# Hybrid encoder layers on 8 cores: the order of gates, output matrices and weight roundings in two stages

## The chip, the cores and the metric

The kernel runs on 8 cores of one Trainium2 chip. Each core computes 128 of the 1024 output rows and shares nothing with the others while it runs, so every core does the same work on other data. The metric is the device time of the slowest core, in microseconds.

Each core has TensorE (PE, matrix products, from SBUF into PSUM), VectorE (DVE), ScalarE (ACT), GpSimd (POOL) and SyncE (SP, which only issues DMAs here). They run their own instruction lists and wait for each other by semaphores. PSUM has 8 banks of 512 columns here: three pairs (`wide0` to `wide2`) and two single ones (`bank0`, `bank1`).

## The reference

Two residual layers over 16 meta tokens and 1024 frames, width 1024:

```python
def _even_layer(h, ...):
    z = _rmsnorm(h, norm_g) @ w_in
    q, k, v, g_sb, u, g_ssm = jnp.split(z, [...], axis=-1)
    y_sb = _stick_breaking(q, k, v).reshape(bsz, L, SB_WIDTH) * jax.nn.silu(g_sb)
    y = jax.nn.gelu(_s5_scan(u, log_dt, a_re, a_im, b_re, b_im, c_re, c_im, d_skip))
    y = y * jax.nn.sigmoid(y @ w_glu + b_glu)
    y_ssm = y * jax.nn.silu(g_ssm)
    return jnp.concatenate([y_sb, y_ssm], axis=-1) @ w_out

def _odd_layer(h, ...):
    z = _rmsnorm(h, norm_g) @ w_in
    q, k, v, gate = jnp.split(z, [...], axis=-1)
    o = _swa_with_sinks(q, k, v, sinks)         # sliding-window attention, 16 heads
    return (o * jax.nn.silu(gate)) @ w_out
```

`_s5_scan` is a diagonal complex recurrence h = A h + B u in 32 groups of 16 channels, with y = Re(C h) + D u.

## The kernel before

**Weights in two parts.** Every weight tile (128 columns of a projection, 1024 deep) is loaded by DMA, rounded by ScalarE (`round_tile`, L215, the high part), and VectorE or GpSimd makes the remainder (`rest_tile`, L222, the low part). TensorE needs both (`wait_tile`) and does three products per block (`tile_product`, L236; in the odd layer `row_product`, L1805). A tile's load waits until the low part of the tile that had its place before is done.

**The input stage** (`input_stage`, up to 124 us) makes from the even layer's input: the S5 input `u`; eight gate tiles, `gs0` to `gs3` (S5) and `gb0` to `gb3` (attention); and the S5's matrices and chunk states. TensorE's order is written out: u products, gs0 to gs3, then for i = 0 to 3: the product gb i, and the transposes w1 2i and w1 2i+1 (L669, the S5 input matrices turned); then v 0 to v 15 (L715, chunk states, products of `w1` with `u`) and z 0 to z 3 (L727, products with the output matrices). Every one of these takes the next of the 8 PSUM banks, and waits until its reader has emptied what stood there 8 places before: w1 5 follows gb0 in its bank, w1 7 follows gb1, v 2 follows gb2, v 5 follows gb3; v 3, 4, 6 and 7 follow w1 4, 5, 6 and 7.

VectorE empties the gates: `scale_gate` (`tt` at L736) multiplies by the inverse root into `mix`. Between the gates it does the low part of the tile four further on (`rest_tile`; after gb0 that of v0, after gb1 that of v1), `scale_u` (u times the inverse root), `keep_inputs`, and `turn_outputs(lo, 2)`, which makes two of the eight output matrices in `ca` from powers and C, by six operations of 512 columns. z 0 waits for all of them (`ca_ready`). Behind them on VectorE come the copy of u (L937), `prepare_radius` and the diagonal; the stage's last operation, an addition to what ScalarE copied out of z, waits for z 3.

ScalarE empties w1 (L646), v (L652) and z (L661, L662), rounds v0 before the silu (L643) of gb0 and v1 before that of gb1. Its list follows TensorE's, but gb 3 stands behind w1 7. A barrier of all engines ends the stage.

**The odd layer's end** (`odd_stage`). Attention works in four pieces, 0 to 3; `weigh(n)` makes the outputs of piece n, `apply_gates(n)` (L2221, VectorE) multiplies them by their gates into `mix1`, `round_mix(half)` (L2038, ScalarE) and `mix_rest(half)` (L2226, VectorE) split two pieces in high and low parts. The output projection has eight weight tiles `oo0` to `oo7` in four pairs: `begin_out(i)` does pair i with the first half of `mix1` and adds the residual (L1929), `end_out(i)` the second half, and ScalarE or VectorE copies the bank out (L2064, L2257) for the store. A begin waits for its two tiles' low parts.

Of the kernel before, what the change touches and what calls it, by code (L numbers as in the profile page):

```python
# [76 lines left out]
TILE = {n: i for i, n in enumerate(TILES)}  # L77
# [132 lines left out]
def round_tile(m, act, i):  # L210

    if m.split_prev[i] is not None:
        act.wait_ge(*m.tile_end[m.split_prev[i]])
    wait_tile_loaded(m, act, i)
    act.activation(m.split[m.split_of[i]][0], m.stage[m.stage_of[i]], ACT.Copy).then_inc(m.w_hi, 1)  # L215
# [158 lines left out]
def input_stage(nc, m, a, area):  # L374
# [72 lines left out]
    with nc.Block() as block:  # L447
# [77 lines left out]
        def _(act):  # L525
# [95 lines left out]
            act.activation(m.ca[:, 1, :, 0], craw[:, 1], ACT.Copy, scale=-1.0).then_inc(c_copied, 1)  # L621

            done = ring.emptied["act"]
            act_order = [key for key in order if key != ("gb", 3)]
            act_order.insert(act_order.index(("w1", 7)) + 1, ("gb", 3))
            for key in act_order:
                n = index[key]
                if key[0] == "ms":
# [103 lines left out]
        def _(dve):  # L732
# [160 lines left out]
            def turn_outputs(lo, n):  # L893
                pr, pi = (pw[:, lo:lo + n, r] for r in range(2))
                turn(m.ca, lo, n, pr, pi, [m.ca[:, r, :, 0] for r in range(2)], t_out, (ALU.add, ALU.subtract))
# [9 lines left out]
            def scale_u(part, lo, hi):  # L905
                dve.wait_ge(u_moved[part], 16 * TC)
                dve.wait_ge(factors, 4)
                ring.wait_emptied(dve, index["ms", 2])
                tt(m.uj[:, lo:hi], m.uj[:, lo:hi], bc(rinv_j, 1, hi - lo), ALU.mult).then_inc(u_scaled, 1)
# [11 lines left out]
            for i, key in enumerate(gates):  # L921
                rest = TILE["gs0"] + 4 + i
                scale_gate(key)
                if rest <= TILE["v1"]:
                    rest_tile(m, dve, rest)
                if i == 1:
                    dve.wait_ge(c_copied, 2)
                if i == 3:
                    scale_u(0, 0, 8 * NU)
                elif i == 5:  # L930
                    scale_u(1, 8 * NU, G)
                    keep_inputs()
                if i % 2:
                    turn_outputs(i, 2)
            dve.nop().then_inc(ca_ready, 1)
            dve.wait_ge(u_scaled, 2)
            dve.tensor_copy(m.uq, m.uj[:, :, NCH - NYC:NCH]).then_inc(uq_done, 1)  # L937
# [704 lines left out]
def odd_stage(nc, m, a, area):  # L1642
    NI = NH1 // HG
    NPR = 4
# [128 lines left out]
    with nc.Block() as block:  # L1773
# [10 lines left out]
        def _(pe):  # L1784
# [136 lines left out]
            def begin_out(i):  # L1921

                wait_pair("oo", i)
                pe.wait_ge(exped, HG * NI)
                pe.wait_ge(m1_lo_done, 1)
                out = outs.bank(i)
                row_product(pair_out(out), "oo", i, m1hi, m1lo, slice(0, OWN), range(HG), True)
                for s in range(2):
                    nc.tensor.matmul(out[:, P * s:P * s + P], h1[:, 2 * i + s, OC], m.ident, start=False, stop=False,  # L1929
                                     skip_group_check=True)  # L1930
# [27 lines left out]
            weigh(3)  # L1958
            begin_out(1)
            begin_out(2)  # L1960
            begin_out(3)
            for i in range(NPR):
                end_out(i)

        @block.scalar
        def _(act):
# [68 lines left out]
            def round_mix(half):  # L2035
                act.wait_ge(gated, 2 * half + 2)
                hs = slice(HG * half, HG * half + HG)
                act.activation(m1hi[:, hs], mix1[:, hs], ACT.Copy).then_inc(m1_hi_done, 1)  # L2038
# [17 lines left out]
            pair_round(act, "oo", 2)  # L2056
            gates.wait_filled(act, gate_index["og", 1])
            round_tile(m, act, TILE["oo6"])
            round_mix(1)
            round_tile(m, act, TILE["oo7"])  # L2060
            for i in range(NPR):
                if outs.by[i] == "act":
                    outs.wait_filled(act, i)
# [29 lines left out]
        def _(dve):  # L2093
# [153 lines left out]
            split_probs(3)  # L2247
            rest_to(TILE["oo3"])
            apply_gates(2)
            rest_to(TILE["oo5"])  # L2250
            apply_gates(3)
            mix_rest(1)
            rest_to(TILE["oo7"])
            for i in range(NPR):
# [75 lines left out]
```

## Time and profile before

| | us |
|---|---|
| median of 3 runs | 438.13 (438.08 to 438.24) |
| the profiled execution | 437.95 |
| its span, slowest core (core 0) | 436.2 |
| spans of the 8 cores | 433.6 to 436.2 |
| PE busy in it | 391.0 (90%) |
| DVE busy | 303.3 (70%) |
| ACT busy | 212.4 (49%) |

A profile shows one execution. The span runs from the first to the last instruction of the core; the execution's time has 1.75 us more. In time rows the columns are start, duration, engine, line and operation with what it writes and reads; in square brackets stands how long the engine had been idle and what released it.

### The profile page before, as it was taken

Reading aid. Unit: us, or ns where it says so; the run is one execution under the profiler, and the core shown is the slowest. Engines: PE = TensorE matmul, PEld = TensorE weight load, DVE = VectorE, ACT = ScalarE, POOL = GpSimd, SP = SyncE. Lnnn points to the kernel's source line nnn. Section 1 sums busy time; section 2 is a strip of 40 time slices with the busy share of each in tenths; the row PEclk is TensorE's granted clock in tenths of the full one; section 3 lists DMA queues with packets and bytes.
Section 4 is the critical chain, followed back from the end, with each engine's and each line's share of the span. In section 5 each row is a group of like instructions: output and inputs, shape, how many; then the busy total and the mean of one; then the engine's idle time right before and its main releaser. Section 6 shows DMA issues by size and latency. Waiting matters only on the chain. (4 is left out here: it accounts for less than half of the span.)

```text
span 436.2 us, 8029 instructions; the slowest of 8 cores (433.6 to 436.2 us)
## 1 busy us (share of the span) xinstructions
PE 391.0 (90%) x3185; PEld 359.4 (82%) x3185; DVE 303.3 (70%) x674; ACT 212.4 (49%) x411; POOL 60.5 (14%) x57
## 2 busy tenths in 40 slices
PE   0799999955979999999999999999997998989777
PEld 0799999945979999999997797566797998979566
DVE  7775697999469999434441055899956667959981
ACT  4768744443640310424422145687745567746840
POOL 1000030300330050024620100221200440000000
PEclk9999999967989999999999999799998999889999
DMA  7999479740046330013200006082300566952201
GB/s 186 329 334 323 138 208 106 202 147 2 2 46 68 95 97 2 2 48 98 98 0 2 2 0 193 1 247 76 98 2 2 151 186 203 283 192 98 96 2 48
DMA packets 16853, 48.08 MB, mean 110 GB/s; under 512 B 5504, under 2 KB 6016, under 8 KB 16672
## 3 DMA queue, kind: packets, MB, share of 16 engines
q1 hardware_dynamic: 15472, 43.24, 33.4%
q0 software_dynamic: 768, 2.16, 4.1%
q10 hardware_dynamic: 576, 2.16, 1.4%
q8 instruction: 25, 0.41, 0.4%
q14 instruction: 12, 0.10, 0.1%
HBM read 43.69 MB, written 2.69 MB: 106 GB/s over the span
## 5 line engine op out<-in xcount | busy, mean ns | idle before, releaser
L236 PE MATMUL wide<-x_hi,w_hi_a 128*128 128x352 f32 (+1 forms) x224 | 72.0, 322 | 13.2 <-DVE w_lo_a L222 13.2
L236 PE MATMUL wide<-x_hi,w_lo_a 128*128 128x352 f32 (+1 forms) x224 | 70.3, 314 | 0.0
L236 PE MATMUL wide<-x_lo,w_hi_a 128*128 128x352 f32 (+1 forms) x224 | 70.2, 314 | 0.0
L236 PEld LDWEIGHTS wide<-x_hi,w_hi_a 128*128 128x128 f32 x224 | 44.0, 196 | 13.6 <-issue 13.5
L222 POOL TENSOR_TENSOR w_lo_a<-w_raw,w_hi_a 128x1024 fp32r<-128x1024 f32 x13 | 32.8, 2532 | 120.3 <-ACT w_hi_a L215 120.3
L236 PEld LDWEIGHTS wide<-x_lo,w_hi_a 128*128 128x128 f32 x224 | 44.2, 197 | 0.0
L236 PEld LDWEIGHTS wide<-x_hi,w_lo_a 128*128 128x128 f32 x224 | 43.8, 196 | 0.0
L1071 PE MATMUL wide<-w_hi_a,x_hi 128*128 128x256 f32 (+1 forms) x104 | 30.2, 290 | 3.2 <-PEq L447 2.5
L215 ACT ACTIVATE w_hi_a<-w_raw 128x1024 fp32r<-128x1024 f32 x25 | 26.1, 1053 | 12.9 <-DMA w_raw<-w_even 7.1
L1071 PE MATMUL wide<-w_lo_a,x_hi 128*128 128x256 f32 (+1 forms) x104 | 30.1, 289 | 0.0
L1071 PE MATMUL wide<-w_hi_a,x_lo 128*128 128x256 f32 (+1 forms) x104 | 29.8, 287 | 0.0
L1188 DVE TENSOR_TENSOR k_or_s<-wide,inverse_root 128x352 f32<-128x352 f32 x10 | 5.1, 523 | 32.3 <-PE wide L236 32.3
L1588 DVE TENSOR_TENSOR_SCAN stick<-stick,zero 128x896 f32<-128x896 f32 (+2 forms) x12 | 25.7, 2142 | 0.0
L1409 PE MATMUL wide<-k_or_s,ca 128*128 128x512 f32 (+2 forms) x48 | 23.9, 622 | 0.0
L1071 PEld LDWEIGHTS wide<-w_hi_a,x_hi 128*128 128x128 f32 (+1 forms) x104 | 19.6, 189 | 3.7 <-issue 2.7
L1071 PEld LDWEIGHTS wide<-w_hi_a,x_lo 128*128 128x128 f32 (+1 forms) x104 | 19.8, 191 | 0.1
L236 PE MATMUL bank<-x_hi,w_hi_a 128*128 128x352 f32 (+1 forms) x64 | 19.9, 310 | 0.0
L1156 ACT ACTIVATE squares<-k_or_s 128x352 f32<-128x352 f32 x12 | 5.9, 494 | 28.7 <-DVE k_or_s L1188 28.6
L222 DVE TENSOR_TENSOR w_lo_b<-x_ring,w_hi_b 128x1024 fp32r<-128x1024 f32 x16 | 19.2, 1218 | 0.7 <-ACT w_hi_b L215 0.7
L1071 PEld LDWEIGHTS wide<-w_lo_a,x_hi 128*128 128x128 f32 (+1 forms) x104 | 19.6, 189 | 0.0
L236 PE MATMUL bank<-x_hi,w_lo_a 128*128 128x352 f32 (+1 forms) x64 | 19.5, 304 | 0.0
L236 PE MATMUL bank<-x_lo,w_hi_a 128*128 128x352 f32 (+1 forms) x64 | 19.4, 304 | 0.0
(394 smaller groups left out, 1088.9 us busy)
## 6 DMA issues: line engine op xcount, KB each, us to landing
w_raw<-w_even SPq DMA_DIRECT2D x20, 512.0 KB, 5.2
x_ring<-w_odd SPq DMA_DIRECT2D x12, 512.0 KB, 5.2
ca<-x_rows SPq DMA_DIRECT2D x8, 512.0 KB, 10.5
w_raw<-w_odd SPq DMA_DIRECT2D x6, 512.0 KB, 5.1
x_ring<-wo_odd SPq DMA_DIRECT2D x5, 512.0 KB, 4.5
x_ring<-x_cols SPq DMA_DIRECT2D x3, 704.0 KB, 10.0
k_or_s<-x_cols SPq DMA_DIRECT2D x3, 704.0 KB, 14.2
x_ring<-w_even SPq DMA_DIRECT2D x4, 512.0 KB, 9.4
```

The lines of the kernel that those rows point to most:

```text
L215: act.activation(m.split[m.split_of[i]][0], m.stage[m.stage_of[i]], ACT.Copy).then_inc(m.w_hi, 1)
L222: eng.tensor_tensor(lo, m.stage[m.stage_of[i]], hi.bitcast(F32), ALU.subtract).then_inc(lo_done(m, i)[0], 1)
L236: ins = nc.tensor.matmul(out, w[:, k], x[:, k, cols], start=(k == 0 and n == 0), stop=(k == KD - 1 and n == 2))
L1071: last = nc.tensor.matmul(out, x[:, k, cols], w[:, 0:2, k, :], start=(k == 0 and j == 0), stop=(k == KD - 1 and j == 2))
L1156: act.activation(squares[u % 2][:, 0:w], dst, ACT.Square).then_inc(squared, 1)
L1188: return dve.tensor_tensor(o, x, y, op)
L1409: nc.tensor.matmul(z[:, c], qd[:, i, :], m.kT[:, i // 3, c], start=True, stop=True, skip_group_check=True)
L1588: return dve.tensor_tensor_scan(back, back, zero.broadcast_to((P, n)), first, ALU.mult, ALU.add)
```

## The change

Three orders are changed, and no operation is added or taken away.

- VectorE in the input stage: output matrices 3 and 4 come after gb0 (with v0's low part) and not before it; 5 to 8 come after gb3 and not around gb2 and gb3. ScalarE there: each pair of w1 copies comes before the rounding and the silu that stood ahead of it.
- ScalarE at the end: oo7 is rounded before the second half of the mix. VectorE there: apply_gates(3) between the low parts of oo4 and oo5, mix_rest(1) behind oo5.
- TensorE at the end: end_out(0) before begin_out(3).

```diff
@@ input_stage, ScalarE
-            act_order = [key for key in order if key != ("gb", 3)]
-            act_order.insert(act_order.index(("w1", 7)) + 1, ("gb", 3))
+            act_order = [key for key in order if key[0] != "gb"]
+            for i in range(4):
+                act_order.insert(act_order.index(("w1", 2 * i + 1)) + 1, ("gb", i))
@@ input_stage, VectorE
-                if i == 3:
+                if i == 1:
+                    turn_outputs(1, 2)
+                elif i == 3:
                     scale_u(0, 0, 8 * NU)
+                elif i == 4:
+                    turn_outputs(3, 2)
                 elif i == 5:
                     scale_u(1, 8 * NU, G)
                     keep_inputs()
-                if i % 2:
-                    turn_outputs(i, 2)
+            turn_outputs(5, 2)
+            turn_outputs(7, 2)
@@ odd_stage, TensorE
             begin_out(2)
+            end_out(0)
             begin_out(3)
-            for i in range(NPR):
+            for i in range(1, NPR):
                 end_out(i)
@@ odd_stage, ScalarE
             round_tile(m, act, TILE["oo6"])
+            round_tile(m, act, TILE["oo7"])
             round_mix(1)
-            round_tile(m, act, TILE["oo7"])
@@ odd_stage, VectorE
             apply_gates(2)
+            rest_to(TILE["oo4"])
+            apply_gates(3)
             rest_to(TILE["oo5"])
-            apply_gates(3)
             mix_rest(1)
```

VectorE in the input stage, from scale_u(0) on. In these rows `ca` and its neighbours are an output matrix pair, `mix<-` is a gate's scaling (wide1 is gb0, bank0 gb1, wide0 gb2, wide2 gb3), `w_lo_a` a low part. Before:

```order
L736 TENSOR_TENSOR v_or_u<-v_or_u,s_query 128x3168
L736 TENSOR_TENSOR ca<-ca,a_powers 128x16x32
L736 TENSOR_TENSOR qT<-ca,a_powers 128x512
L736 TENSOR_TENSOR ca<-ca,a_powers 128x16x32
L736 TENSOR_TENSOR s_query<-ca,a_powers 128x512
L736 TENSOR_TENSOR ca<-ca,qT 128x16x32
L736 TENSOR_TENSOR ca<-ca,s_query 128x16x32
L736 TENSOR_TENSOR mix<-wide1,inverse_root 128x208
L222 TENSOR_TENSOR w_lo_a<-w_raw,w_hi_a 128x1024
L736 TENSOR_TENSOR mix<-bank0,inverse_root 128x208
```

After:

```order
L737 TENSOR_TENSOR v_or_u<-v_or_u,s_query 128x3168
L737 TENSOR_TENSOR mix<-wide1,inverse_root 128x208
L222 TENSOR_TENSOR w_lo_a<-w_raw,w_hi_a 128x1024
L737 TENSOR_TENSOR ca<-ca,a_powers 128x16x32
L737 TENSOR_TENSOR qT<-ca,a_powers 128x512
L737 TENSOR_TENSOR ca<-ca,a_powers 128x16x32
L737 TENSOR_TENSOR s_query<-ca,a_powers 128x512
L737 TENSOR_TENSOR ca<-ca,qT 128x16x32
L737 TENSOR_TENSOR ca<-ca,s_query 128x16x32
L737 TENSOR_TENSOR mix<-bank0,inverse_root 128x208
```

The scaling of gb0 and v0's low part moved ahead of a pair of matrices; further on the scalings of gb2 and gb3 move ahead of another in the same way.

VectorE at the end of the odd layer, from the gating of piece 2 (`mix1<-mix1,bank0`) and piece 3 (`bank1`) to the last low parts (`w_lo_a` oo4 and oo5, `split_x1` oo6 and oo7). Before:

```order
L2221 TENSOR_TENSOR mix1<-mix1,bank0 64x512
L222 TENSOR_TENSOR w_lo_a<-x_ring,w_hi_a 128x1024
L222 TENSOR_TENSOR w_lo_a<-w_raw,w_hi_a 128x1024
L2221 TENSOR_TENSOR mix1<-mix1,bank1 64x512
L2226 TENSOR_TENSOR mix1_lo<-mix1,mix1_hi 128x512
L222 TENSOR_TENSOR split_x1<-w_raw,split_x1 128x1024
L222 TENSOR_TENSOR split_x1<-x_ring,split_x1 128x1024
```

After:

```order
L2227 TENSOR_TENSOR mix1<-mix1,bank0 64x512
L222 TENSOR_TENSOR w_lo_a<-x_ring,w_hi_a 128x1024
L2227 TENSOR_TENSOR mix1<-mix1,bank1 64x512
L222 TENSOR_TENSOR w_lo_a<-w_raw,w_hi_a 128x1024
L2232 TENSOR_TENSOR mix1_lo<-mix1,mix1_hi 128x512
L222 TENSOR_TENSOR split_x1<-w_raw,split_x1 128x1024
L222 TENSOR_TENSOR split_x1<-x_ring,split_x1 128x1024
```

Only the gating of piece 3 and oo5's low part changed places.

## Rows read from the trace of the kernel before

**Rows 1.** The table of cores: span and mean granted TensorE clock

```profile
core 0: 436.2 us, clock 0.961
```

**Rows 2.** Waits of 76 to 125 us, core 0: total, times, longest

```profile
PE wide L669 <- DVE mix L736: 5.4, 1, 5.4
PE wide L715 <- DVE mix L736: 4.8, 1, 4.8
```

**Rows 3.** TensorE in time in the input stage, core 0

```profile
93.56 1.09 PE L669 MATMUL wide<-ident,k_or_s 128*128 128x128 f32 x4 [5.41 <-DVE mix L736]
...
105.54 4.70 PE L715 MATMUL wide<-v_or_u,x_ring 128*64 128x132 f32 x40 [4.79 <-DVE mix L736]
...
114.58 0.38 PE L727 MATMUL bank<-ca,s_rows 128*48 128x128 f32 x2
```

**Rows 4.** VectorE in time in the input stage, core 0

```profile
89.18 0.68 DVE L736 TENSOR_TENSOR ca<-ca,a_powers 128x512 f32<-128x512 f32 x1
...
93.04 0.38 DVE L736 TENSOR_TENSOR mix<-wide,inverse_root 128x208 f32<-128x208 f32 x1
...
95.77 1.23 DVE L222 TENSOR_TENSOR w_lo_a<-w_raw,w_hi_a 128x1024 fp32r<-128x1024 f32 x1 [0.94 <-ACT w_hi_a L215]
96.92 1.25 DVE L736 TENSOR_TENSOR v_or_u<-v_or_u,s_query 128x1056 f32<-128x1056 f32 x1
...
101.16 0.69 DVE L736 TENSOR_TENSOR ca<-ca,a_powers 128x512 f32<-128x512 f32 x1
...
105.02 0.66 DVE L736 TENSOR_TENSOR mix<-wide,inverse_root 128x208 f32<-128x208 f32 x2
...
109.56 0.60 DVE L937 COPY u_query<-v_or_u 128x832 f32<-128x832 f32 x1
...
123.06 0.68 DVE L736 TENSOR_TENSOR v_or_u<-v_or_u,s_rows 16x512 f32<-16x512 f32 x1 [7.92 <-ACT v_or_u L662]
```

**Rows 5.** ScalarE in time, the rounding of v0, core 0

```profile
89.68 1.06 ACT L215 ACTIVATE w_hi_a<-w_raw 128x1024 fp32r<-128x1024 f32 x1 [4.57 <-DMA w_raw<-w_even]
```

**Rows 6.** Stretches: length, busy PE, PEld, DVE, ACT, POOL, granted clock, DMA, GB/s

```profile
105.50:107.50 2.00, 1.96 (x18) 1.87 (x20) 2.00 (x5) 2.00 (x5) 0.00 (x0) 0.50 0.00 0
...
110.00:112.00 2.00, 2.00 (x30) 2.00 (x28) 1.79 (x14) 1.12 (x3) 0.00 (x0) 0.73 0.00 0
...
124.20:130.00 5.80, 5.80 (x36) 5.80 (x37) 5.73 (x4) 2.26 (x3) 3.50 (x2) 0.71 0.72 74
```

**Rows 7.** SyncE's weight loads (L201) over the whole span

```profile
DMA to landing us min/median/max: 3.9/5.1/15.4
```

**Rows 8.** GpSimd and VectorE side by side in the key stage

```profile
124.01 0.87 POOL L1036 MEMSET s_query<- 128x928 f32 x1 [5.64 <-POOLq L447]
...
153.03 4.75 POOL L222 TENSOR_TENSOR w_lo_a<-w_raw,w_hi_a 128x1024 fp32r<-128x1024 f32 x2 [23.66 <-ACT w_hi_a L215]
```

```profile
124.05 1.99 DVE L1188 TENSOR_TENSOR s_rows<-k_or_s,a_powers 128x848 f32<-128x848 f32 x2 [0.31 <-PEq L447]
...
153.19 4.63 DVE L1188 TENSOR_TENSOR s_rows<-k_or_s,a_powers 128x16 f32<-128x16 f32 x2
```

**Rows 9.** VectorE and ScalarE in time at the end, core 0

```profile
420.09 1.21 DVE L222 TENSOR_TENSOR w_lo_a<-w_raw,w_hi_a 128x1024 fp32r<-128x1024 f32 x1
...
424.46 1.22 DVE L222 TENSOR_TENSOR split_x<-x_ring,split_x 128x1024 fp32r<-128x1024 f32 x1
...
433.55 0.42 DVE L2257 COPY rows<-wide 128x256 f32<-128x256 f32 x1 [2.41 <-PE wide L1805]
```

```profile
417.19 1.04 ACT L215 ACTIVATE split_x<-w_raw 128x1024 fp32r<-128x1024 f32 x1
```

**Rows 10.** TensorE in time at the end, core 0

```profile
419.33 0.40 PE L1897 MATMUL bank<-split_mix,v_hi 80*64 80x512 f32 x1
...
425.78 0.47 PE L1805 MATMUL wide<-split_x,mix_hi 128*128 128x256 f32 x2 [2.28 <-DVE split_x L222]
...
427.62 0.36 PE L1805 MATMUL wide<-w_hi_b,mix_hi 128*128 128x256 f32 x1
```

## What the change does to the time, predicted before it was run

> **What bounds the kernel now.** I began with the table of cores: core 0 ends last at 436.2 us, so all the sums below are made on core 0 [rows 1]. The diff touches two stretches, the second half of the input stage (76 to 124 us) and the last 20 us, so I read each by its waits and then by the time rows of each engine.
>
> In the input stage the list of waits has TensorE standing twice, 5.4 and 4.8 us, both for VectorE writing `mix`, which is the scaling of a gate [rows 2]. The rows of TensorE show where. It finishes w1 4 at 88.15 (93.56 less 5.41) and starts w1 5 at 93.56; then, after v 1, it stands until 105.54, when v 2 starts [rows 3]. Both are waits for a PSUM bank in the ring of eight: w1 5 reuses the bank of gb0, v 2 that of gb2. Both products had long been made, gb2's ahead of w1 4 in TensorE's own order. The late one is VectorE, which computes output matrices between the gates: 89.18 to 93.04, then gb0 is scaled; 101.16 to 105.02, then gb2 [rows 4]. After 105.54 TensorE runs v 2 to v 15, then z from 114.58, and ScalarE's last copy of z frees VectorE's last addition at 123.06 [rows 3, 4]. VectorE had waited 7.92 us for it. So the end of the stage hangs on TensorE's chain v, z, and VectorE has slack only after its last output matrix (109.56). The next stage begins after a barrier on every engine, so what is gained by 123.06 moves all the rest rigidly.
>
> At the end, TensorE stands 2.28 us before begin_out(3), at 425.78, for VectorE's low part of the weight tile oo7, which ran 424.46 to 425.68; from 427.62 it runs the four end_outs, and the last copy starts at 433.55 [rows 9, 10].
>
> **Input stage, step by step.** Up to the end of scale_u(0) at 89.18 nothing is moved, as output matrices 1 and 2 keep their place.
>
> - gb0 is scaled at 89.18 in place of 93.04. TensorE followed that scaling by 0.52 (93.04 to 93.56), so w1 5 starts at 89.7: its gap shrinks from 5.4 to 1.5 us. This gives nothing by itself, since v 2 is held by gb2.
> - The added wait: the low part of v0 now stands ahead of output matrices 3 and 4, and ScalarE rounds v0 only at 89.68, when its load lands, for 1.06 us [rows 5]. VectorE waits from 89.5 to 90.76. Queued behind it are all later gates. Price 1.26 us. The old wait for v1's rounding (0.94 in the row at 95.77) falls away, since that comes at 96 now.
> - From 90.76: the low part 1.15, the two matrices 3.86 (89.18 to 93.04), scaling gb1 0.35, low part of v1 1.15, scale_u(1) and the kept inputs 4.24 (96.92 to 101.16) [rows 4]. Sum 10.75, so gb2 is scaled at 101.5 in place of 105.02 and v 2 starts at 102.0 in place of 105.54. **Gain 3.5 us.** It is the 3.86 of the matrices taken from in front of gb2, less the net 0.33 of waiting.
> - Matrices 5 to 8 now follow both gates: both scalings with one pair of matrices take 4.54 (105.02 to 109.56), the other pair 3.86, so they end at 101.5 + 8.4 = 109.9, against 109.56 before [rows 4]. z needs them. If v keeps its length (9.04 us from 105.54 to 114.58), z starts at 111.05, 1.1 us after they are there, so they are covered; were v shorter by more than that, they would be the bound.
> - ScalarE: copies of w1 now stand ahead of each silu. The copies of w1 4 and 5 are done by 97.6, behind silu gb1 at 96.5; w1 6 and 7 follow silu gb2, from about 102.3 to 103.4. The banks of w1 4 to 7 are needed by v 3, 4, 6 and 7, from 102.9 on, one per 0.9 us, so nobody waits. Cost nothing; without that cover it would be at most the two copies, 1.1 us.
> - After the matrices VectorE still has the copy of u, the powers and the diagonal before it must meet z. They took 109.56 to 115.14 (123.06 less the wait of 7.92) and would end at 115.5, while z's last copy would end at 119.5. Covered.
>
> How long v takes hangs on TensorE's clock. At 105.5 the granted clock was 0.50, the level of 1.2 GHz, and it came back to 2.4 GHz at about 111 (mean 0.73 in 110 to 112) [rows 6]. Five products took 4.70 us at the low level [rows 3]. TensorE had stood for 4.79 us before that; in the new order it stands about 4 us before v 2, and 2.7 us before w1 7. So I take the same slow start and the same 9.04 us. The bounds: all at 2.4 GHz, half of 0.94 for each of 14, 6.6 us, which would make the matrices the bound, z at 110.1, 0.95 more gained; all at 1.2 GHz 13.2 us, 4.1 lost, leaving a loss of 0.6 in this stage.
>
> The Trainium skill, "TensorE: Matmul & The Clock Gate", section "What's actually happening", says that the array is throttled by default and that activity releases the throttle. By that rule v 2 must start slow, as its gap of 4 us stays, and the 431.8 of the first rival below loses its chance against 432.7. The trace agrees in one place, the 0.50 at 105.5 behind the gap of 4.79 [rows 3, 6].
>
> GpSimd clears w3 once v 15 is done; before this lay at 114.86 to 118.4, behind VectorE's small powers, and now it falls over them. The nearest rows point both ways: VectorE took 4.63 us for two products of 16 columns, which began 0.16 after GpSimd's subtractions and ended with them; under the memset at 124.01 two products of 848 columns took 1.99, about 1.2 ns a column each, so with nothing on top of their own time [rows 8]. I take nothing, as the memset is the same operation. The upper bound is the memset's 3.5 us: then VectorE is ready at 119.0, still 0.5 ahead of z.
>
> The Trainium skill, "GPSIMD Engine Reference", section "Specifications", says that GpSimd shares its SBUF interfaces with VectorE and that instructions with two SBUF inputs contend. By it the upper bound would hold, and the sum would be the same.
>
> **The last 20 us.** VectorE did oo4, oo5, apply_gates(3), mix_rest(1), oo6, oo7. Now apply_gates(3) comes before oo5: it starts at 420.09, where oo5 did [rows 9], since the last product of weigh(3) ended at 419.73 [rows 10]. ScalarE, which rounded oo6 from 417.19 for 1.04 [rows 9], has oo7 done by 419.3 and rounds the mix during oo5's low part, so mix_rest doesn't wait for it. oo5 moves back by the 0.6 of the gate, to 420.7 to 421.9; mix_rest(1) takes 0.6 more and oo6 and oo7 1.13 each, with 0.1 at the end, which is 424.8 (0.9 earlier).
>
> TensorE: begin_out(2), which waits for oo5, starts at 422.0 in place of 421.4, 0.6 lost. A begin_out takes 1.84 (425.78 to 427.62), so end_out(0) fills 423.85 to 425.26 (an end_out takes 1.41, a quarter of what lies between 427.62 and the last filling at 433.5, less 0.25 of drain) [rows 10]. oo7 was ready at 424.9, so begin_out(3) starts at 425.3 with no wait and ends at 427.1. Three end_outs and the drain: 431.6 in place of 433.53. **Gain 1.9 us**: the wait of 2.28 gone with the 0.25 of drain ahead of it, and 0.6 new. What is late next is TensorE itself. Copies and stores keep their distance, since the last three banks still fill 1.41 apart. The bounds of this term are nothing (were begin_out(3) still last, the wait merely moved) and those 2.5.
>
> **The sum.** 436.2 - 3.5 - 1.9 = 430.8 us of span. The profiled execution took 437.95, 1.75 more than its span, so 432.55; the median of the runs, 438.13, is 0.18 above it, so 432.7 us.
>
> **Rivals.**
> 1. v runs at the full clock for most of its length. For it: TensorE's gap at 88 shrinks. Against: the gap ahead of v 2 does not. Then the matrices at 109.9 hold z: 431.8. With GpSimd's memset stretching VectorE's chain to 119.0, against z's copies at 118.5, it would be 432.3.
> 2. The clock falls in one more stretch than now. Each stage has such stretches: from 124.2 the mean was 0.71 over 5.8 us, that is 3.4 us at half speed and 1.7 us lost [rows 6]. Any move of the later gaps can add one, in a stretch where TensorE is the bound: 434.4. One less gives 431.0. For it: v and the first products sit right behind gaps; against: a rigid shift moves gap and work alike.
> 3. v at the low clock throughout: 438.13 + 0.6 - 1.9 = 436.8. It would need a clock that stays low under full work for 13 us, where the rows show a return after 5.6.
> 4. The last orders gain nothing: 434.6. This is the case in which the change doesn't do what it says there. Against it is that oo7's low part has nothing in front of it but work that has been counted.
> 5. **Slower.** VectorE's new wait stands on one load, v0's. Before, its low part had 2.6 us of cover behind the matrices; now every later microsecond of landing goes straight to gb2 and v 2. It landed about 5.2 us after its issue; the slowest such load of this kernel took 15.4 [rows 7]. From 5.4 us more than now (10.6 in all) the kernel is slower than before, and at 15.4 it is 438.13 + 10.2 - 5.4 = 442.9. Against: its issue and what shares the DMA queues then are not moved.
>
> **Chances.** Forecast 0.58; rival 1 0.13; rival 2 0.14 for one more and 0.04 for one less; rival 3 0.02; rival 4 0.05; rival 5 0.04. The range 431.0 to 434.6 takes in the forecast with rivals 1, 2 and 4, 0.94 by these cases, and no less will do, as the clock can take either end. About 0.2% (0.9 us) is what a measurement can tell from no change. Faster: all but rival 5, 0.96; of rival 5's 0.04, whose landing can be anything above, same 0.01 and slower 0.03.
>
> **What would show it.** In the new profile: scaling of gb0 near 89.2 and of gb2 near 101.5; a wait of about 1.2 us of VectorE for ScalarE's w_hi_a ahead of v0's low part; v 2 at 102.0; the last output matrix at 109.9 and z at 111, not waiting for VectorE; the last addition of the stage at 119.5. At the end, counted from the final store: no wait before begin_out(3), 0.6 us before begin_out(2). The prediction fails if v 2 does not start 3.5 us earlier, if the clock's low stretches differ in number, or if z is found waiting for the matrices.

## The result, and the profile after

The changed kernel took 433.17 us (median of 433.00, 433.17 and 433.72) against 438.19 for the kernel before (438.08 to 438.73, four runs beside it). The ratio is 0.9886, with an interval of 0.9867 to 0.9905, so the change gained 5.0 us by the medians and 4.2 to 5.8 by the interval. Forecast were 432.7 us and a gain of 5.4. (In some executions of either kernel two to four cores show a mean granted clock of 0.86 to 0.94 and the whole takes about 448 us or more, 449.45 in one of the changed kernel's four; these are left out everywhere, so that below a kernel can have one time only or no ratio, and expectations that give the changed kernel 433.4 or 433.5 us or a gain of 4.7 go by a median that still held that one.)

The profiled execution took 433.17. Its table of cores, which answers to [rows 1]:

```profile
core 0: 430.9 us, clock 0.964
core 1: 428.8 us, clock 0.968
core 2: 431.4 us, clock 0.964
...
core 7: 431.2 us, clock 0.964
```

Core 2 is the slowest, and I read it against core 0 of before. The two suit each other: VectorE starts scale_u(0), behind which its changed order begins, at 85.80 on the one and at 85.81 on the other, so that times of the two can be compared directly up to the end of the stage. Waits of 84 to 122 us, core 2, as [rows 2]:

```profile
DVE v_or_u L737 <- ACT v_or_u L663: 4.1, 1, 4.1
...
PE wide L716 <- DVE mix L737: 3.4, 1, 3.4
PE bank L670 <- DVE mix L737: 3.3, 1, 3.3
...
DVE w_lo_a L222 <- ACT w_hi_a L215: 1.7, 1, 1.7
```

TensorE in time, as [rows 3]; the numbers are the start, the duration, and in brackets the idle time ahead with what ended it:

```profile
89.68 0.63 PE L670 MATMUL wide<-ident,k_or_s 128*128 128x128 f32 x4 [1.54 <-DVE mix L737]
...
102.39 4.69 PE L716 MATMUL wide<-v_or_u,x_ring 128*64 128x132 f32 x40 [3.43 <-DVE mix L737]
...
111.44 0.38 PE L728 MATMUL bank<-ca,s_rows 128*48 128x128 f32 x2
```

VectorE in time, as [rows 4], and under it ScalarE's rounding of v0, as [rows 5]:

```profile
85.80 3.45 DVE L737 TENSOR_TENSOR v_or_u<-v_or_u,s_query 128x3168 f32<-128x3168 f32 x1
89.17 0.37 DVE L737 TENSOR_TENSOR mix<-wide,inverse_root 128x208 f32<-128x208 f32 x1
91.21 1.23 DVE L222 TENSOR_TENSOR w_lo_a<-w_raw,w_hi_a 128x1024 fp32r<-128x1024 f32 x1 [1.67 <-ACT w_hi_a L215]
92.35 0.68 DVE L737 TENSOR_TENSOR ca<-ca,a_powers 128x512 f32<-128x512 f32 x1
...
96.20 0.38 DVE L737 TENSOR_TENSOR mix<-bank,inverse_root 128x208 f32<-128x208 f32 x1
...
101.87 0.66 DVE L737 TENSOR_TENSOR mix<-wide,inverse_root 128x208 f32<-128x208 f32 x2
...
110.27 0.59 DVE L942 COPY u_query<-v_or_u 128x832 f32<-128x832 f32 x1
...
119.93 0.68 DVE L737 TENSOR_TENSOR v_or_u<-v_or_u,s_rows 16x512 f32<-16x512 f32 x1 [4.07 <-ACT v_or_u L663]
```

```profile
90.11 1.06 ACT L215 ACTIVATE w_hi_a<-w_raw 128x1024 fp32r<-128x1024 f32 x1 [4.05 <-DMA w_raw<-w_even]
```

The gate gb0 is scaled at 89.17, then VectorE waits 1.67 us for v0's rounding; gb2 is scaled at 101.87 where it was 105.02, and v 2 starts at 102.39 where it was 105.54. That is 3.15 us (3.5 forecast). From there to the last addition nothing has changed in length: v takes 9.05 us (9.04), and from z's start to the addition pass 8.49, as before (114.58 to 123.06). The clock took as much of v as before on this core: its stretches, as [rows 6], show the low level of 1.2 GHz from v 2 up to 108 and full speed behind it.

```profile
106.00:108.00 2.00, 2.00 (x22) 2.00 (x21) 1.97 (x4) 0.78 (x3) 0.00 (x0) 0.50 0.03 8
108.00:110.00 2.00, 2.00 (x39) 2.00 (x37) 1.97 (x4) 1.66 (x5) 0.00 (x0) 1.00 0.00 0
```

The end, VectorE and TensorE in time on core 2, as [rows 9, 10]:

```profile
415.24 0.67 DVE L2227 TENSOR_TENSOR mix<-mix,bank 64x512 f32<-64x512 f32 x1
415.84 1.21 DVE L222 TENSOR_TENSOR w_lo_a<-x_ring,w_hi_a 128x1024 fp32r<-128x1024 f32 x1
417.08 0.68 DVE L2227 TENSOR_TENSOR mix<-mix,bank 64x512 f32<-64x512 f32 x1
417.80 1.23 DVE L222 TENSOR_TENSOR w_lo_a<-w_raw,w_hi_a 128x1024 fp32r<-128x1024 f32 x1
418.94 0.69 DVE L2232 TENSOR_TENSOR mix_lo<-mix,mix_hi 128x512 fp32r<-128x512 f32 x1
...
420.68 1.22 DVE L222 TENSOR_TENSOR split_x<-x_ring,split_x 128x1024 fp32r<-128x1024 f32 x1
...
428.76 0.42 DVE L2264 COPY rows<-wide 128x256 f32<-128x256 f32 x1 [2.41 <-PE wide L1810]
```

```profile
419.12 0.36 PE L1810 MATMUL wide<-w_hi_a,mix_hi 128*128 128x256 f32 x1 [0.65 <-DVE w_lo_a L222]
...
422.48 0.40 PE L1810 MATMUL wide<-split_x,mix_hi 128*128 128x256 f32 x2
```

The wait of 2.28 us ahead of begin_out(3) is gone: the row at 422.48 has no bracket. A short one, 0.65, stands ahead of begin_out(2), for oo5.

The profile of either kernel can be cut into stretches at four of its events, on every core. The table is worked out from the start times of the rows of VectorE and TensorE (us; "other" is scale_u(0)'s start and what lies between the stage and the end):

| | slowest core before (0) | slowest core after (2) | all cores before | all cores after |
|---|---|---|---|---|
| start of scale_u(0) | 85.81 | 85.80 | 84.5 to 85.8 | 84.5 to 86.1 |
| to v 2 | 19.73 | 16.59 | 19.73 | 14.83 to 16.59 |
| v 2 to z | 9.04 | 9.05 | 8.37 to 9.06 | 7.99 to 9.24 |
| z to the last addition | 8.48 | 8.49 | 8.49 | 8.49 |
| to apply_gates(2) | 295.30 | 295.31 | 294.7 to 295.5 | 295.2 to 295.5 |
| to the last copy | 15.19 | 13.52 | 15.2 | 13.5 to 14.0 |
| to the end | 2.65 | 2.64 | 2.6 to 2.7 | 2.6 to 3.0 |

The whole gain of 4.8 us between the two spans is in two lines, 3.14 and 1.67.

### The profile page after: what moved, and what is told of

Same layout as the page of the kernel before. It is cut to its first block and busy times, and to the rows that moved or that the text cites. A ratio compares the mean times of both kernels' runs of the same rounds, so it can differ in the third digit from the quotient of the medians.

```text
span 431.4 us, 8029 instructions; the slowest of 8 cores (428.7 to 431.4 us)
## 1 busy us (share of the span) xinstructions
PE 389.8 (90%) x3185; PEld 358.1 (83%) x3185; DVE 302.3 (70%) x674; ACT 212.4 (49%) x411; POOL 60.6 (14%) x57
## 5 line engine op out<-in xcount | busy, mean ns | idle before, releaser
L236 PEld LDWEIGHTS wide<-x_hi,w_hi_a 128*128 128x128 f32 x224 | 43.3, 193 | 13.5 <-issue 13.4
L1076 PEld LDWEIGHTS wide<-w_lo_a,x_hi 128*128 128x128 f32 (+1 forms) x104 | 19.7, 189 | 0.0
```

What stands on the lines that cost most here:

```text
L236: ins = nc.tensor.matmul(out, w[:, k], x[:, k, cols], start=(k == 0 and n == 0), stop=(k == KD - 1 and n == 2))
L1076: last = nc.tensor.matmul(out, x[:, k, cols], w[:, 0:2, k, :], start=(k == 0 and j == 0), stop=(k == KD - 1 and j == 2))
```

## The experiments

The theory is that of the forecast: two separate gains that add up, the first one given back in part to VectorE's wait for v0's rounding, which stands on the load. The rivals that remain after the profile are these: that one of the gains hides behind the other, that ScalarE's new order brings something by itself, that GpSimd's clearing costs something, and that the wait is not what holds v 2.

**One half alone.** The first kernel has the input stage's edits and the end of before; the second has the end's edits and the input stage of before.

The input half alone, e1, against the changed kernel:

```diff
-            end_out(0)
             begin_out(3)
-            for i in range(1, NPR):
+            for i in range(NPR):
...
-            round_tile(m, act, TILE["oo7"])
             round_mix(1)
+            round_tile(m, act, TILE["oo7"])
...
-            rest_to(TILE["oo4"])
-            apply_gates(3)
             rest_to(TILE["oo5"])
+            apply_gates(3)
```

> The changed order of the input stage alone, the end as before. My theory: the gain of the change is two independent terms, since a barrier stands between them. Counted from scale_u(0) on, v 2 starts 3.1 to 3.5 us earlier than before on the cores where VectorE waits for v0's rounding (16.3 us after it, 19.7 before), so about 435.0 us. Rival, that most of the gain of 4.7 us comes from this stage and the end gave little: 433.9. Rival, that the input stage gave little: 437.

Measured: 434.88 us (433.42 to 435.25), ratio 0.992 [0.9896, 0.9944]. To v 2 the cores take 14.83 to 17.14 us, at the end 15.2 on six of them.

The end alone, e2, against the changed kernel:

```diff
-            act_order = [key for key in order if key[0] != "gb"]
-            for i in range(4):
-                act_order.insert(act_order.index(("w1", 2 * i + 1)) + 1, ("gb", i))
+            act_order = [key for key in order if key != ("gb", 3)]
+            act_order.insert(act_order.index(("w1", 7)) + 1, ("gb", 3))
...
-                if i == 1:
-                    turn_outputs(1, 2)
-                elif i == 3:
+                if i == 3:
                     scale_u(0, 0, 8 * NU)
-                elif i == 4:
-                    turn_outputs(3, 2)
                 elif i == 5:
                     scale_u(1, 8 * NU, G)
                     keep_inputs()
-            turn_outputs(5, 2)
-            turn_outputs(7, 2)
+                if i % 2:
+                    turn_outputs(i, 2)
```

> The changed orders of the odd layer's end alone, the input stage as before. My theory: the stretch from the gating of piece 2 to the last copy falls from 15.2 to 13.5 us, so about 436.5 us, and this with the run of the input stage alone adds up to the gain of the whole change within 0.5 us. Rival, that it gives the 1.9 of the prediction: 436.3 with 13.3 us in that stretch. Rival, that it gives nothing by itself: 438.2.

Measured: 436.2 us (435.84 to 436.41), ratio 0.9955 [0.9939, 0.9971]. To v 2 19.7 us on every core, at the end 13.5 on five and 13.95 on three.

By the medians (438.09 before, on this chip) the halves gain 3.2 and 1.9, in sum 5.1, where the whole change gained 5.0. The gains are separate and add up; neither hides the other.

**The wait for v0.** Output matrices 3 and 4 are put between the scaling of gb0 and v0's low part, so that they stand once more where the load has time to land. gb1 and all behind it keep their place.

e3, against the changed kernel:

```diff
                 scale_gate(key)
+                if i == 4:
+                    turn_outputs(3, 2)
                 if rest <= TILE["v1"]:
                     rest_tile(m, dve, rest)
...
-                elif i == 4:
-                    turn_outputs(3, 2)
                 elif i == 5:
```

> The changed kernel with v0's low part behind the third and fourth output matrices, so that VectorE no longer waits for v0's load. My theory: this wait (0.9 to 1.7 us, up to 1.7 on the slowest cores) is the part of the input stage's term that came out smaller than predicted, and every later us of that load goes to v 2. v 2 starts 15.0 us after scale_u(0) on all cores alike, and the kernel takes 432.0 us. Rival: z is held by the last output matrix anyway, and v only becomes longer: 433.4, as the changed kernel.

Measured: 430.96 us (430.12 to 431.22), ratio 0.9834 [0.9817, 0.9851], faster than the changed kernel, whose interval begins at 0.9867. VectorE in time on its slowest core (3), whose scale_u(0) starts at 85.80 too:

```profile
89.17 0.37 DVE L737 TENSOR_TENSOR mix<-wide,inverse_root 128x208 f32<-128x208 f32 x1
89.45 0.68 DVE L737 TENSOR_TENSOR ca<-ca,a_powers 128x512 f32<-128x512 f32 x1
...
93.31 1.22 DVE L222 TENSOR_TENSOR w_lo_a<-w_raw,w_hi_a 128x1024 fp32r<-128x1024 f32 x1
...
100.11 0.66 DVE L737 TENSOR_TENSOR mix<-wide,inverse_root 128x208 f32<-128x208 f32 x2
```

The low part at 93.31 has no wait, and gb2 is scaled at 100.11, 1.76 earlier than in the changed kernel (101.87). From scale_u(0) to v 2 it is 14.82 or 14.83 us on all eight cores. In the changed kernel the same stretch is 14.83 on core 1, where VectorE didn't wait, and on the others 14.83 plus their wait plus 0.09 (core 2: 14.83 + 1.67 + 0.09 = 16.59). So the wait for v0 costs its own length, and it is the only thing that makes the cores differ there. It is not all that parts the two times: between the slowest cores of the two profiled executions (429.3 and 431.4 us) v 2 gives 1.76, and a v of 7.99 in place of 9.05 gives 1.06, of which 0.7 is lost again behind the stage. What e3 owes to the shorter v isn't shown to be its order's doing, as three of its cores took 9.1 to 9.2.

**The wait lengthened.** ScalarE rounds v0 behind its copies of w1 2 and 3, so that VectorE always waits for it.

e9, against the changed kernel:

```diff
-                    if TILE["gs0"] + 4 + (i if g else i + 4) <= TILE["v1"]:
+                    if TILE["gs0"] + 4 + (i if g else i + 4) <= TILE["v1"] and key != ("gb", 0):
...
+                    if key[1] == 3:
+                        round_tile(m, act, TILE["v0"])
```

> The changed kernel with ScalarE rounding v0 behind the copies of w1 2 and 3 and not ahead of the silu of gb0, which puts it about 1 us later where the load has landed early. My theory: each microsecond by which v0's high part is late goes to v 2. On every core v 2 starts 14.8 us after scale_u(0) plus VectorE's wait for ScalarE's w_hi_a, and no core has less than 0.5 us of that wait; the cores lie at 15.5 to 18. Rival: VectorE's time is not the sum, and v 2 stays at 14.8 to 16.6 as in the changed kernel, whatever the wait.

Measured: one execution, 433.15 us. The wait on core 3, and gb2's scaling:

```profile
91.82 1.23 DVE L222 TENSOR_TENSOR w_lo_a<-w_raw,w_hi_a 128x1024 fp32r<-128x1024 f32 x1 [2.36 <-ACT w_hi_a L215]
...
102.48 0.66 DVE L739 TENSOR_TENSOR mix<-wide,inverse_root 128x208 f32<-128x208 f32 x2
```

To v 2 it is 17.28 us on all eight cores: 14.83 + 2.36 + 0.09. The expectation had the cores between 15.5 and 18. The spread between them goes away, as the wait is now on ScalarE's own work and not on a landing. The slope of one from wait to v 2, read off the changed kernel's cores, is confirmed at a wait that was set by hand. The time of the whole is no slower than the changed kernel's, because v was short on these cores (7.9 to 8.25 us against 9.05), which this one execution can't tell from chance.

**VectorE's order alone, ScalarE's order alone.** Both have the end of before; the first has only the edit of VectorE in the input stage, the second only that of ScalarE.

VectorE alone, e5, against e1:

```diff
-            act_order = [key for key in order if key[0] != "gb"]
-            for i in range(4):
-                act_order.insert(act_order.index(("w1", 2 * i + 1)) + 1, ("gb", i))
+            act_order = [key for key in order if key != ("gb", 3)]
+            act_order.insert(act_order.index(("w1", 7)) + 1, ("gb", 3))
```

> Of the input stage only VectorE's order is changed; ScalarE keeps the copies of w1 behind the silus, and the end is as before. My theory: VectorE's order carries the gain, ScalarE's is cover. gb3 then waits for w1 0's copy, which stands behind v0's rounding (about 91.5 in place of 86), so TensorE stands some 1.5 us more before gb3, but v 2 is held by gb2 as it is; from v 3 on the copies of w1 4 to 7 come a little late, at most 1 us. 434.9 to 435.8 us. Rival, that ScalarE's order is half of the gain: 436.5.

ScalarE alone, e6, against e1:

```diff
-                if i == 1:
-                    turn_outputs(1, 2)
-                elif i == 3:
+                if i == 3:
...
-                elif i == 4:
-                    turn_outputs(3, 2)
...
-            turn_outputs(5, 2)
-            turn_outputs(7, 2)
+                if i % 2:
+                    turn_outputs(i, 2)
```

> Of the input stage only ScalarE's order is changed; VectorE's and the end are as before. My theory: v 2 starts 19.7 us after scale_u(0), as before, since it is held by VectorE's scaling of gb2, and v 3 follows it without ScalarE's copy between them; 437.5 to 438.2 us. Rival: a gain of 1 us or more from copies that free banks earlier.

Measured: 434.87 us (434.12 to 435.47), ratio 0.9911 [0.988, 0.9942] for VectorE's order alone, which is that of the whole input half (0.992); and 438.78 in one execution for ScalarE's alone, with 19.73 us to v 2 on all cores, as before. So the whole gain of the input stage is VectorE's. ScalarE's order only covers: without it TensorE waits once more, ahead of the gate gb3, in the list of waits of core 0 in the first of the two kernels:

```profile
PE wide L236 <- ACT x_ring L646: 1.1, 1, 1.1
```

This wait lies in the time in which TensorE would stand for gb2 anyway (its wait there is 3.6 us on that core), so it costs nothing here.

**GpSimd's clearing.** The third thing that the forecast left between two bounds, nothing and 3.5 us.

e8, against the changed kernel:

```diff
-            pool.memset(m.w3, 0.0)
```

> The changed kernel without GpSimd's clearing of w3, so the matrices of the S5 outputs keep old values in places and the output isn't the reference's. My theory: the clearing stops VectorE's small copy and scaling for up to 3.5 us on some cores of the changed kernel, and costs nothing because VectorE then still comes 0.2 us ahead of z. Without it no such stop is found on any core, VectorE waits 3.8 to 4.3 us before the stage's last addition on all of them, and the stretch from the start of z to that addition stays 8.49 us. Rival: the stretch gets shorter than 8.49 on the cores that were stopped.

Measured: one execution, 434.26 us; from z to the last addition 8.49 on all cores, as with the clearing, and VectorE waits there 3.0 to 4.3 us (3.8 to 4.3 expected). That the whole is no faster has nothing to do with the clearing: its slowest core waited 2.38 us for v0's rounding. In the changed kernel the clearing did reach the upper bound on three cores, though. GpSimd and VectorE in time on its core 0:

```profile
110.53 3.51 POOL L522 MEMSET x_ring<- 128x4096 f32 x1 [25.44 <-PE bank L716]
```

```profile
110.28 0.17 DVE L737 TENSOR_TENSOR scratch<-scratch 128x16 f32<-128x16 f32 x1
110.49 3.58 DVE L792 TENSOR_SCALAR scratch<-scratch 128x16 f32<-128x16 f32 x1
110.58 3.51 DVE L794 COPY a_powers<-a_powers 128x32 f32<-128x32 f32 x1
114.12 0.26 DVE L737 TENSOR_TENSOR scratch<-a_powers 128x16 f32<-128x16 f32 x2
...
118.73 0.68 DVE L737 TENSOR_TENSOR v_or_u<-v_or_u,s_rows 16x512 f32<-16x512 f32 x1 [0.33 <-ACT v_or_u L663]
```

A scaling of 16 columns and a copy of 32 begin around the clearing's start and end with it, at 114.07 and 114.09, against 114.04. On core 4 of the kernel without the clearing the same two take 0.17 us:

```profile
108.84 0.17 DVE L791 TENSOR_SCALAR scratch<-scratch 128x16 f32<-128x16 f32 x1
108.92 0.17 DVE L793 COPY a_powers<-a_powers 128x32 f32<-128x32 f32 x1
```

VectorE is then only 0.33 us ahead of z (0.34 and 0.19 on cores 3 and 5), where on the other cores of the changed kernel it is 3.8 to 4.3 ahead. There the clearing starts when the scaling and the copy are over, and the two-input products under it run at their own pace, as on core 2:

```profile
111.73 3.51 POOL L522 MEMSET x_ring<- 128x4096 f32 x1 [27.24 <-PE bank L716]
```

```profile
111.36 0.17 DVE L794 COPY a_powers<-a_powers 128x32 f32<-128x32 f32 x1
...
111.75 0.17 DVE L800 SCALAR_TENSOR_TENSOR a_powers<-a_powers 128x16 f32<-128x16 f32 x1
...
112.16 0.26 DVE L737 TENSOR_TENSOR scratch<-a_powers 128x16 f32<-128x16 f32 x2
```

The cost stayed covered on all cores of that execution, by 0.2 us on the tightest. This is luck of the start, not a property of the order. e7 below has the same input stage, and on its core 2 the clearing began 0.07 us behind the copy of u, which then took 4.03 us in place of 0.59:

```profile
107.71 4.03 DVE L942 COPY u_query<-v_or_u 128x832 f32<-128x832 f32 x1
107.78 3.51 POOL L522 MEMSET x_ring<- 128x4096 f32 x1 [24.50 <-PE bank L716]
```

ScalarE's first copy of z stood 3.63 us for that copy, and from z to the last addition it was 9.03 us, so that the clearing cost 0.54 there; the core wasn't the slowest.

The Trainium skill, "GPSIMD Engine Reference", section "Specifications", has GpSimd and VectorE share SBUF interfaces, with contention for VectorE's instructions in a 2-port perf mode and for those with two SBUF inputs. The forecast drew on the second kind alone. Under this memset it does not come out: the two-input operations ran at their own pace, and a copy and a scaling were held for up to 3.58 us. Whether these two ran in a 2-port mode no row here shows.

**The gates ahead of all the matrices.** gb0 to gb2 directly behind scale_u(0), then matrices 3 and 4 and v0's low part.

e4, against the changed kernel:

```diff
-            gates = [("gs", i) for i in range(4)] + [("gb", i) for i in range(4)]
...
+            scale_u(0, 0, 8 * NU)
+            for i in range(3):
+                scale_gate(("gb", i))
+            turn_outputs(3, 2)
+            rest_tile(m, dve, TILE["v0"])
+            scale_gate(("gb", 3))
+            rest_tile(m, dve, TILE["v1"])
+            scale_u(1, 8 * NU, G)
+            keep_inputs()
             turn_outputs(5, 2)
             turn_outputs(7, 2)
```

> The changed kernel with gb0, gb1 and gb2 scaled one after the other right behind scale_u(0), then matrices 3 and 4, v0's low part, gb3, and the rest as in the change. My theory: TensorE's waits for gb1 and gb2 are gone, v 0 to v 7 run early, v 8 waits for ScalarE's copy of v 0, which waits for the kept inputs, and from then on the last output matrix bounds z: it starts about 23.0 us after scale_u(0), against 25.0 to 25.6 in the changed kernel, so 431.2 us. If GpSimd's clearing of w3 falls on VectorE's small copies, the stage's last addition may be late by up to 1 us, 432.2. Rival, that z follows v 15 and v stays slow at the low clock, starting later than the matrices: 432.5 and z waiting for nothing of VectorE.

Measured: 431.77 us (431.23 to 432.41), ratio 0.986 [0.9841, 0.988]. v is now out of the way early, and z waits for the output matrices: it starts 22.7 us after scale_u(0)'s start on every core, against 22.7 to 24.0 in e3. The slowest cores of the two profiled executions differ by little more than the start of scale_u(0) (86.04 against 85.80; 31.21 and 31.31 from there to the last addition). So the order gains nothing over e3, and the 0.8 us between the medians, with overlapping intervals, are not explained.

**The low parts of v last of all.** The same, and both low parts go behind the last matrix, where VectorE has nothing to do but small operations.

e11, against e4:

```diff
-            rest_tile(m, dve, TILE["v0"])
             scale_gate(("gb", 3))
-            rest_tile(m, dve, TILE["v1"])
...
             turn_outputs(7, 2)
             dve.nop().then_inc(ca_ready, 1)
+            rest_tile(m, dve, TILE["v0"])
+            rest_tile(m, dve, TILE["v1"])
```

> The gates scaled first, the low parts of v0 and v1 behind the last output matrix, and the copy of u ahead of matrices 7 and 8, so that it isn't caught by GpSimd's clearing of w3. My theory: with v0's load out of VectorE's way and 2.3 us less ahead of the last matrix, z starts about 20.5 us after scale_u(0) if the matrices bound it, and the stage's last addition comes 8.5 us later, 29.0 after scale_u(0), against 31.2 with the gates first and 32.4 to 34.1 in the change. About 429.5 us. Rival: v 8 to v 15, which wait for ScalarE's first copy of v and may run at the low clock, end later than the matrices: 30 to 31 us and 430.5 to 431.5. Rival, that VectorE's powers, now behind two more operations, come after z: 30 us.

Measured: 431.08 us (430.57 to 431.25), without a ratio, and 1.6 above the expected 429.5. z starts 20.95 us after scale_u(0)'s start (20.5 expected), but takes 9.9 to 10.16 us to the last addition on all cores, where nearly all cores of the other kernels take 8.49. The time falls where the first rival had it, but not by its reason, as v ended well ahead of the matrices. TensorE in time on core 0, and its stretches:

```profile
105.33 0.63 PE L728 MATMUL bank<-ca,s_rows 128*48 128x128 f32 x2 [3.96 <-issue]
105.75 0.63 PE L728 MATMUL bank<-ca,uT 128*48 128x128 f32 x2
...
108.54 0.38 PE L728 MATMUL wide<-ca,s_rows 128*48 128x128 f32 x2
```

```profile
98.00:101.00 3.00, 3.00 (x58) 3.00 (x56) 2.93 (x6) 3.00 (x12) 0.00 (x0) 1.00 0.02 5
105.40:108.20 2.80, 2.80 (x14) 2.68 (x15) 2.73 (x7) 0.00 (x0) 0.00 (x0) 0.50 0.22 66
108.60:112.00 3.40, 3.40 (x33) 3.40 (x32) 2.92 (x24) 2.35 (x4) 0.00 (x0) 1.00 0.17 65
```

v ran at full clock; then TensorE stood 3.96 us for the output matrices, and z's first seven rows (two products each) ran at 1.2 GHz, 0.43 us from start to start, where behind them it is 0.22. That is the 1.5 us. In e4, core 3 has such a gap (3.47) and 10.16 us, and core 0 a gap of 1.98, a granted clock of 1.00 behind it and 8.49. An earlier v bought a longer gap, and the gap was paid in z.

**The end without VectorE's part.** The changed kernel with the old order of VectorE at the end, and the new ones of TensorE and ScalarE.

e7, against the changed kernel:

```diff
-            rest_to(TILE["oo4"])
-            apply_gates(3)
             rest_to(TILE["oo5"])
+            apply_gates(3)
```

> The changed kernel with VectorE's old order at the end (oo5 ahead of the gating of piece 3), TensorE's and ScalarE's changed. My theory: begin_out(2) waits for nothing, end_out(0) hardly, but oo7's low part is ready only 0.6 to 0.7 us after end_out(0) is done, so the stretch from the gating of piece 2 to the last copy takes 13.9 us in place of 13.5 and the kernel 433.7. Rival, that the 0.65 us wait before begin_out(2) is a pure loss of the change: 432.9 and 12.9 us.

Measured: 433.76 us (432.94 to 434.11), ratio 0.988 [0.9844, 0.9916]. The end takes 13.78 to 13.81 us, 0.3 more than with all three edits (13.50 to 13.52). Of the end's 1.67 us, 1.4 are thus TensorE's and ScalarE's: end_out(0) fills the time in which oo7 isn't ready, and oo7 has no rounding to wait for. VectorE's 0.3 is not safe: of the 56 cores of the profiled executions with all three edits (the changed kernel, e2, e3, e4, e8, e9, e11), 31 have an end of 13.5 us, 19 one of 13.8 to 14.0 and six one of 15.4, in the mean 13.86, while e7's eight all have 13.8. So this edit is not shown to gain anything on the average.

**The change once more**, on the chip of the last series.

> The changed kernel itself, on the chip and in the call of the last run of this list, so that they can be compared. Theory: 433.5 us, as before, with cores between 14.8 and 17.9 us from scale_u(0) to v 2.

Measured: 432.15 and 433.1 us, the first 0.85 below the lowest of the three above, and no ratio. From scale_u(0) to v 2 its cores take 14.8 to 17.0 us (14.8 to 17.9 expected).

## Why the prediction was right, and where its terms were off

The forecast of 432.7 us was 0.47 below the median. The direction and both mechanisms of the sum were as forecast, and two terms were mis-sized. Two reasons did not hold, those for the clock in v and for GpSimd's clearing, and there the number was right by luck.

- **TensorE's gap at 88.** Forecast: w1 5 at 89.7, its gap 1.5. Measured 89.68 and 1.54. That it gives nothing by itself is seen in the 3.4 us for which TensorE still stood ahead of v 2.
- **The added wait, too small.** Forecast 1.26 us, measured 1.67 on the slowest core and 0 to 1.60 on the others. This moves v 2 from the forecast 102.0 to 102.39, and the term of 3.5 us becomes 3.14. The failed step is the price: it was taken from the one core whose trace was being read. Across the eight cores of the kernel before, ScalarE began to round v0 at 3.08 to 4.80 us after scale_u(0)'s start, 3.87 on core 0. The slowest core counts, so a wait that stands on a load has to be priced from the later of the eight. At 4.80 it would have been 2.2 us; the changed kernel's slowest core drew 4.31.
- **The rest of VectorE's chain.** 10.75 us forecast from 90.76 to the scaling of gb2, 10.66 measured (91.21 to 101.87). Right. The matrices ended at 110.1 and z started 1.3 us behind them, at 111.44, so they were covered as the forecast had it, with 111.05 for z.
- **ScalarE.** Nothing, as forecast; e6 shows no gain and e5 no loss.
- **The length of v and the clock.** 9.04 forecast, 9.05 measured on the core that counts. The gaps that the forecast reasoned from were 3.43 us ahead of v 2 (4 forecast) and 3.31 ahead of w1 7 (2.7). But a gap ahead of v 2 does not settle how v runs: on core 5 v 2 started at 100.89 at full clock, the low level came at 102 and left between 105 and 106, and v took 7.99. Half of the first rival came about there, a shorter v, though z didn't wait for the matrices.

```profile
101.00:102.00 1.00, 1.00 (x20) 1.00 (x21) 1.00 (x3) 1.00 (x3) 0.00 (x0) 0.99 0.00 0
```

  Where v runs without a wait it took 7.9 to 9.25 us over all kernels here. The gap ahead of it alone does not order these (in e3 it is 3.94 us on all eight cores, and v takes 7.9 to 9.2), and what does is open. The Trainium skill, "TensorE: Matmul & The Clock Gate", section "What's actually happening", has throttling as the default and activity as what releases it, and e11's z agrees, with 0.50 behind 3.96 us of standing. The forecast's step from it, that v 2 must start slow behind a gap of 4 us, does not come out: core 5's didn't behind 2.57 us, nor core 3's of e3 behind 3.94.
- **GpSimd's clearing.** The forecast took nothing and kept 3.5 us as the bound, with VectorE then 0.5 ahead of z. On three cores the bound was reached and 0.2 to 0.34 us of lead were left. The number was right by the cover, while the reason given for nothing, that the memset had not touched VectorE's products before, was read from two-input products and didn't hold for copies and scalings. The bound itself was too low: where the clearing met the copy of u, in e7, VectorE's delay reached z's copies and cost 0.54 us.
- **The end, too large.** Forecast 1.93, measured 1.67. The wait ahead of begin_out(3) is gone, as forecast; begin_out(2) starts 3.88 us after apply_gates(2) in place of 3.04, so 0.84 was lost and not 0.6. Half of the 0.24 is that the inserted gate costs VectorE 0.72 from start to start (417.08 to 417.80) and not 0.6, the other half that this gate itself starts 0.11 later, at 1.84 us behind the one before in place of 1.73. The rival in which the end gains nothing (434.6) is excluded by e2.
- On cores 0, 3 and 4 the end took 13.9 to 14.0. On core 0 the granted clock was 0.50 from 411 to 413, and weigh(3)'s last product came 0.48 us late for apply_gates(3). With its new place that gate meets TensorE sooner, which was not in the forecast. It fell on cores that weren't the slowest: it took 0.4 of the 1.67 where it did. In e4 one core, in e9 two and in e11 three had an end of 15.4 us. The old order has such cores too, at 15.9 in place of 15.2 on two of e1, so that there the same lateness costs less. On core 2 of e9 the granted clock was 0.50 from 412 to 415, and VectorE waited 1.9 us for weigh(3), so the whole of this term can be lost on a core:

```profile
412.00:415.00 3.00, 3.00 (x16) 3.00 (x16) 3.00 (x4) 2.16 (x3) 0.00 (x0) 0.50 0.02 5
```

The two terms missed by 0.36 and 0.26 us, in sum 0.62, and the span was 431.4 where 430.8 was forecast. The time missed by less, 0.47, because the forecast added 0.18 for the median over the profiled execution, and this time the profiled execution was itself the median.

## What to carry to other kernels

When an edit takes away the work that stood between a load and its first use, price the new wait from all cores of the trace and by the late ones, since the slowest core sets the time, and put other work there: with one pair of matrices left as cover for the load the same order of gates gave 430.96 us against 433.17, though only 1.76 us of it is shown to be the wait's. Once the bound engine's gap is short, ask what the next gap costs in clock as well as in time: moving v still earlier put 4 us of standing ahead of z, and z gave 1.5 of it back.

## What the runs showed of the hardware that was not expected

A memset of GpSimd (128x4096, 3.51 us) stopped VectorE's copies and scalings till it ended, even of 16 columns (3.58 us in place of 0.17), while VectorE's operations with two input tiles ran beside it at their own pace (0.26 us for two products of 16 columns; 1.99 for two of 848 in [rows 8], the first of which lay under a memset of 0.87). Under GpSimd's own subtraction it was two-input products that were held (4.63 us for two of 16 columns, [rows 8]). So which pair of operations meets matters, and a start that is shifted by a fraction of a microsecond decides whether VectorE is held for 3.5 us or not at all.

The effect of a gap of TensorE on the clock can come late: on core 1 of e11 z's first three rows took 0.38 us each behind a gap of 3.97, and only then came rows of 0.63.
